# The low half of a weight tile, made by VectorE and POOL together

### Which function is being tuned?

```python
h = x
for l in range(DEPTH):
    hn = rms_norm(h, attn_norm_g[l])
    h = h + hybrid_mixer(hn, ..., w_in[l], w_out[l], ...)       # proj = hn @ w_in; ...; merged @ w_out
    h = h + memory_cross_attention(rms_norm(h, xattn_norm_g[l]), rms_norm(mem, mem_norm_g[l]),
                                   w_xq[l], w_xkv[l], w_xo[l])
...
```

### Which lines change?

The subtraction of a tile's low half is divided by columns. VectorE does the first three quarters, POOL the rest, each with a semaphore of its own; TensorE, and the next load into the raw buffer, wait for both.

```diff
-                lo = add("lo", src=hi.src, hi=hi.dst, dst=w_lo[i % NPART][:, 0:weights[i][1]], top=hi.done, done=sig("lo"))
-                converted[i] = lo.done
-                raw_free[i % NRAW] = [lo.done]
+                lo = add("lo", src=hi.src, hi=hi.dst, dst=w_lo[i % NPART][:, 0:weights[i][1]], cut=weights[i][1] * 3 // 4,
+                         top=hi.done, done=sig("lo"), rest=sig("lo_rest"))
+                converted[i] = [lo.done, lo.rest]
+                raw_free[i % NRAW] = [lo.done, lo.rest]
...
-                    w.wait_ge(st.there, *st.free)
+                    w.wait_ge(*st.there, *st.free)
...
                 if st.kind == "lo":
+                    c = slice(0, st.cut)
                     w.wait_ge(st.top)
-                    eng.tensor_tensor(st.dst, st.src, st.hi.bitcast(F32), ALU.subtract).then_inc(S["lo"], 1)
+                    eng.tensor_tensor(st.dst[:, c], st.src[:, c], st.hi[:, c].bitcast(F32), ALU.subtract).then_inc(S["lo"], 1)
...
         def gpsimd(eng):
             w = Engine(eng, S)
             for st in steps:
-                if st.kind == "split" and st.lo_by == "split_g":
+                if st.kind == "lo":
+                    w.wait_ge(st.top)
+                    eng.tensor_tensor(st.dst[:, st.cut:], st.src[:, st.cut:], st.hi[:, st.cut:].bitcast(F32),
+                                      ALU.subtract).then_inc(S["lo_rest"], 1)
+                elif st.kind == "split" and st.lo_by == "split_g":
```

### What does the profiler show before the change?

One profiled execution on the slowest core, in us unless ns is written; L12 is line 12 of the kernel. 1 busy time (PEld: TensorE's weight loads), 2 busy tenths in 40 slices (PEclk: granted clock), 3 DMA queues, 4 the chain that ended last, 5 costly groups with the idle time before them and its releaser, 6 DMA issues. The chain is left out here.

```text
span 1715.5 us, 30118 instructions
## 1 busy us (share of the span) xinstructions
PE 1616.0 (94%) x11863; PEld 1507.1 (88%) x11863; DVE 1018.8 (59%) x1883; ACT 845.8 (49%) x1622; POOL 404.4 (24%) x396
## 2 busy tenths in 40 slices
PE   5799999999996999999699999999999999899999
PEld 5688888888886999997588799999999998699999
DVE  6666756766745555546844546555555555766653
ACT  4556646547545444434354545444444445554442
POOL 2541314431504221111112232221222111132210
PEclk9999999999997999999799989999999999999999
DMA  6333435333324555543223235555555565245564
GB/s 211 99 112 105 142 117 154 123 99 118 129 87 134 174 172 172 179 153 104 67 88 103 84 125 182 177 172 174 168 176 173 166 181 170 74 160 183 187 186 134
DMA packets 73948, 245.00 MB, mean 143 GB/s; under 512 B 9168, under 2 KB 12496, under 8 KB 73808
## 3 DMA queue, kind: packets, MB, share of 16 engines
q1 hardware_dynamic: 73808, 243.08, 43.7%
HBM read 242.00 MB, written 1.05 MB: 142 GB/s over the span
## 5 line engine op out<-in xcount | busy, mean ns | idle before, releaser
L1321 PE MATMUL bank<-xa_hi,w_hi 128*128 128x272 f32 (+1 forms) x2136 | 631.2, 295 | 23.9 <-DVE w_lo L1574 14.5
L1323 PE MATMUL bank<-xa_hi,w_lo 128*128 128x272 f32 (+1 forms) x2136 | 619.9, 290 | 0.0
L1322 PE MATMUL bank<-xa_lo,w_hi 128*128 128x272 f32 (+1 forms) x2136 | 619.5, 290 | 0.0
L1574 DVE TENSOR_TENSOR w_lo<-w_raw,w_hi 128x1024 fp32r<-128x1024 f32 (+2 forms) x472 | 575.1, 1222 | 72.0 <-ACT w_hi L1446 71.0
L1446 ACT ACTIVATE w_hi<-w_raw 128x1024 fp32r<-128x1024 f32 (+2 forms) x472 | 471.4, 1003 | 129.3 <-PE bank L1323 114.4
L1321 PEld LDWEIGHTS bank<-xa_hi,w_hi 128*128 128x128 f32 x2136 | 411.4, 193 | 42.8 <-issue 19.4
L1322 PEld LDWEIGHTS bank<-xa_lo,w_hi 128*128 128x128 f32 x2136 | 411.0, 192 | 0.5
L1323 PEld LDWEIGHTS bank<-xa_hi,w_lo 128*128 128x128 f32 x2136 | 411.0, 192 | 0.0
L1321 PE MATMUL bank<-ffn_hi,w_hi 128*128 128x272 f32 (+1 forms) x704 | 201.7, 287 | 0.0
L1322 PE MATMUL bank<-ffn_lo,w_hi 128*128 128x272 f32 (+1 forms) x704 | 201.3, 286 | 0.0
L1323 PE MATMUL bank<-ffn_hi,w_lo 128*128 128x272 f32 (+1 forms) x704 | 200.9, 285 | 0.0
(11 more groups left out here) (289 smaller groups left out, 2224.5 us busy)
## 6 DMA issues: line engine op xcount, KB each, us to landing
w_raw<-in_ffn_in SPq DMA_DIRECT2D x176, 512.0 KB, 3.3
w_raw<-in_ffn_out SPq DMA_DIRECT2D x64, 512.0 KB, 3.5
w_raw<-in_w_in SPq DMA_DIRECT2D x48, 512.0 KB, 3.3
w_raw<-in_ev_in SPq DMA_DIRECT2D x41, 512.0 KB, 3.3
w_raw<-in_ffn_out SPq DMA_DIRECT2D x32, 384.0 KB, 4.1
w_raw<-in_w_out SPq DMA_DIRECT2D x16, 512.0 KB, 3.3
w_raw<-in_od_in SPq DMA_DIRECT2D x10, 512.0 KB, 3.3
w_raw<-in_w_xk SPq DMA_DIRECT2D x8, 512.0 KB, 3.2
```

Source lines behind the costliest of these rows:

```text
L1321: eng.matmul(o, w_h, a_h, start=first, stop=False)
L1322: eng.matmul(o, w_h, a_l, start=False, stop=False)
L1323: return eng.matmul(o, w_l, a_h, start=False, stop=last)
L1574: eng.tensor_tensor(st.dst, st.src, st.hi.bitcast(F32), ALU.subtract).then_inc(S["lo"], 1)
```

### How fast was the old version?

| | us |
|---|---|
| median of 3 runs (range) | 1714.0 (1713.59 to 1715.75) |
| the profiled execution's own time | 1717.61 |
| its span | 1715.5 |
| TensorE matmuls (PE) busy | 1616.0 (94%) |
| VectorE (DVE) busy | 1018.8 (59%) |
| ScalarE (ACT) busy | 845.8 (49%) |
| POOL busy | 404.4 (24%) |
| w_lo on VectorE (L1574), 472 instructions | 575.1, mean 1.222 each |

### What did the forecast say?

The prediction took TensorE, busy for 94% of the span, to set the time; 18 waits at 0.4 us each add about 7 us, the first tile gains 0.2 us at most: 1714 + 7 = 1721 us, range 1711 to 1736.

### Faster or slower?

The edit hardly moved the run time (+0.48%).

| | before | after |
|---|---|---|
| median, us (runs) | 1716.46 (9) | 1724.14 (9) |
| range, us | 1713.59 to 1720.57 | 1720.09 to 1732.53 |
| ratio after / before, 95% interval | | 1.0048 [1.0031, 1.0064] |
| span of the profiled execution, us | 1715.5 | 1724.2 |
| span less TensorE busy, us | 99.5 | 105.0 |

The account below looks back on a forecast made before the run.

Parts of the forecast that it names:

- TensorE sets the time and hides the subtraction in most stages: Where the change acts: TensorE busy 94% of the span; only first-tile wait and five at L1341 can pay, 9.2 us together.
- VectorE is not relieved: Over 472 tiles: a pair needs about 1.4 us against 1.22 whole, some 70 us more VectorE work, hidden under TensorE.
- the parts start together: At each divided tile: both parts wait for the same high half, so as a rule they start together.
- The row that the price came from: Trace beside POOL's seven additions (0.99 us each instead of about 0.73): VectorE's two 768-column subtractions took 1.37 instead of 0.95.
- the way to the other side: Parts hardly disturb each other: tile ready 0.27 us sooner, VectorE freed of 130 us, near 1709 us; faster by over 0.2%: 0.13.
- The first tile: TensorE's wait ahead of the first weight tile: the change gains 0.2 us at most there.
- Thirteen waits for POOL's sums and low halves of activations: TensorE's eight waits for sums (11.8 us) and five for activations' low halves (8.7 us): 0.4 us more each.
- Five waits for w_lo: TensorE's waits at L1341, where a tile's last quarter now stands behind POOL's additions: 0.4 us more each.

Follow-up runs that it names:

- the unwaited work: Against the changed kernel: from the ninth tile VectorE makes three quarters, POOL subtracts 256 constant columns into w_lo's idle last quarter, unwaited; ratio to before 1.0024.
- the relief alone: Against the changed kernel: no part on POOL; from the ninth tile VectorE makes three quarters, the last keeps old numbers; 1705.1 us, ratio to before 0.9936.

### Why was the prediction right in its time, and wrong in two of its terms?

The main cause, in numbers: taking a quarter of this subtraction off VectorE makes the kernel 0.64% faster (1705.1 us, with nobody making the quarter); giving POOL an equal amount of work that nobody waits for takes 0.88 points back (ratio 1.0024 to before); and waiting for POOL's quarter costs 0.24 points more (1.0048). Some 11 us gained, 15 and 4 lost, 8 lost in all. The gain and the price of the unwaited work are clear of the noise (0.9936 [0.9914, 0.9958], 1.0024 [1.0007, 1.0041]); the 0.24 points for the waits are at its edge, as the interval of the change is [1.0031, 1.0064].

- TensorE sets the time and hides the subtraction in most stages: right. With only the 272 feed-forward tiles divided the ratio was 1.0002 [0.9987, 1.0016].
- VectorE is not relieved, since each pair runs side by side and needs 1.4 us: wrong. Its time for w_lo fell from 575.1 to 501.3 us, where some 70 us more were forecast. The step that failed is that the parts start together. In the trace after, 279 of the 472 pairs (counted in it) do not overlap, because each engine reaches its part in its own queue; and where they did start together, on the first tile, POOL's piece paid (1.50 us instead of 0.74) and VectorE's did not (0.96). The row that the price came from showed the other order, VectorE starting beside POOL's running additions (1.37 us instead of 0.95). The Trainium skill, in the page "SBUF — State Buffer", section "SBUF: two separate sides", says that a VectorE operation with two inputs in SBUF and a GpSimd operation that reads SBUF take a shared pair of ports by turns, and that whichever starts first holds it for its whole instruction, while the other is fully blocked. By who paid, these rows agree; that the other is blocked fully they don't show, as POOL's piece ended 0.59 us after VectorE's and takes 0.74 alone.
- The relief was priced, as the way to the other side, at some 5 us (1709 us): too little. It is 11 us, and not by waits for w_lo, which stayed (24.1 us against 23.7). The waits for POOL's sums fell from 11.8 to 9.1 us: at six norms POOL's last addition, which runs beside VectorE's subtraction, ended 0.26 us sooner (1.53 us instead of 1.79) because that subtraction was 0.27 us shorter, and at one the squares came sooner through VectorE's queue. The first tile, priced at a gain of 0.2 us at most, lost 0.3 in the change.
- Thirteen waits for POOL's sums and low halves of activations, pushed back by 0.4 us each: as waits against before this did not happen (11.8 to 12.0 us, 8.7 to 8.7). The mechanism is there all the same. Against the relief alone, an unwaited piece on POOL raised the waits for its sums from 9.1 to 12.8 us, and those for three other products of POOL by 4.8. The relief hid it in the comparison with before. With the piece put ahead of POOL's own work in its queue, the kernel was slower still, 1.0104.
- Five waits for w_lo at 0.4 us each: too small. Waits for w_lo rose by 6.1 us (23.7 to 29.8), 1.8 of them at one tile whose quarter stood behind a rotary embedding. With the ten tiles at such places whole again, half of the loss went (1.0024 [1.0009, 1.0040]).
- Left out of the sum: TensorE's own time. Its clock is granted at 2.4 or at 1.2 GHz, and the more of the time it is at 1.2, the longer the same 11,863 matmuls take: in the profiled executions 3.2 us longer beside 5.5 us more standing still (mean clock 0.967 to 0.965 of 2.4 GHz), and with the relief alone 5.2 us less beside 9.2 us less standing still (0.971). One pair shows little, as the clock lay between 0.964 and 0.971 in 17 executions of the kernel before. The means over executions are 0.968 before, 0.966 after, 0.9705 with the relief alone and 0.966 with the unwaited work. That the standing still brings the clock down is not shown: with POOL's part cut to 32 columns or an eighth, TensorE stood still as long as in the change (104.5 and 104.2 us against 105.0), and the clock was 0.969.

So 7 us were forecast and 8 measured by luck, because two errors cancelled: a relief of 11 us was left out of the sum, and a price of 19 us was put at 7.

What stays open: how the 15 us of POOL's unwaited work divide between POOL's own products coming later and VectorE being slowed. TensorE's waits for POOL's own products rose by 8.5 us, those for w_lo by 0.3. But a wait for POOL can have its cause in VectorE: at the sums 1.9 of 3.7 us lie in POOL's queue and 1.7 in squares that came later, while at the rotary embedding of the keys (2.8 us) three of POOL's pieces stood ahead. Holding POOL, without work, until VectorE's part of each tile was done gave 0.9958 [0.9943, 0.9972], which overlaps with the relief alone, so what the order in POOL's queue costs without work in it is not shown. A POOL operation of the same length that leaves VectorE alone was not tried. Open too is what moved the clock.

### What carries over to other kernels?

Work given to an engine with idle time is not free if that engine works through one queue with products for which the bottleneck waits: here a piece of 0.87 us on an engine that was 24% busy cost more than the relief of one that was 59% busy gave. Price relief and price apart, each by a run of its own (leave the moved work out; then do it where nobody waits), since their difference hides both. And a buffer released by two engines is released by the later: a load, and what stands behind it in the DMA queue, moves with it, here at one place to 2.5 us after VectorE's part was done, where before it went out at once.

### What did the runs show of the hardware that was not expected?

Which of two elementwise operations on VectorE and POOL pays for running side by side went by who began. VectorE 0.05 us ahead: 0.96 us for 768 columns, POOL 1.50 for 256 instead of 0.74. POOL already running: VectorE 1.26 us at 570.18 instead of 0.95 at 573.69, and POOL's two pieces in a row beside it 1.44 at 569.19, 0.72 each and so not slowed. Counted over the trace after: the 213 subtractions of 768 columns that VectorE began while POOL was idle took 0.95 us at the median, the 186 that it began beside a running operation of POOL 1.26.

More standing still can come with slower matmuls: from the run with the relief alone to the one with the unwaited piece, TensorE stood still 9.9 us longer and its matmuls, the same number of them, took 8.3 us longer, at a mean granted clock of 0.966 instead of 0.971. It need not: with only 32 columns on POOL, it stood still 5.0 us longer than in the kernel before (104.5 against 99.5), and its matmuls took 2.0 us less.
